# 48 instead of 32 tokens of the PEER layer computed sparsely, with packing, fetches and gate layout moved to match

## The chip, the cores and the metric

One core of a Trainium2 chip runs the whole program. The metric is the device time of one execution in microseconds (us), as a median over runs. The profiler recorded one execution more, and all rows below are from it. Its engines are TensorE (PE, with its weight loads as PEld), VectorE (DVE), ScalarE (ACT), GpSimd (POOL) and SyncE (SP); DMAs are issued by SP, POOL and ACT and share 16 DMA engines.

## The reference

Two transformer blocks on 256 tokens of width 2048, in float32. The change lies in the last layer of the first block, a PEER layer (a choice of 128 of 16384 experts for each token):

```python
def peer(h, w_q, sub_keys, expert_u, expert_v):
    q = (xt @ w_q).reshape(T, 8, 2, 128)
    s = jnp.einsum('thpd,hpnd->thpn', q, sub_keys)
    s_half, i_half = lax.top_k(s, 16)
    # the 256 sums of two halves per head, the 16 best of them, their softmax g, expert ids idx
    ...
        u = expert_u[ic]                     # 128 rows of 2048 per token
        a = jnp.einsum('cd,ced->ce', xc, u)
        w = gc * jax.nn.gelu(a)
        return jnp.einsum('ce,ced->cd', w, expert_v[ic])
```

Around it stand attention layers with their projections before, and a second block with attention and a feed-forward layer of width 8192 after. expert_u and expert_v have 16384 rows of 2048 values each, 134 MB.

## The kernel before, in words

**Pieces.** All large matrices stream through SBUF in pieces of 128 x 1024 float32 (512 KB). SP loads piece m into one of five raw buffers (load_piece) once wlo of piece m - 5 is done. ACT rounds it to float32r (split_hi: whi, three buffers), DVE subtracts that from raw (split_lo: wlo, three buffers), and PE multiplies with both. In the two PEER stages each piece has 16 matmuls (gemm_wide, L434, and wide_piece, L2008): eight with a 128 x 128 block of whi as weights, whose moving operand is the tokens' high and low part side by side (2 x TD columns), then eight with wlo and the high part alone (TD columns). TD is the number of tokens that take the dense path. peer_u and peer_v have 256 pieces each, four pieces are a unit, 64 units a stage.

**Dense and sparse tokens.** Of 256 tokens, TD = 224 go through all 16384 experts: peer_u gives all dot products, gelu is taken (gelu_store writes it to the scratch scr_a), and peer_v multiplies gelu times a gate matrix that is zero but at the chosen experts (scr_g, 16384 x TD). The gates come there by gate_scatter: 224 indirect DMAs of POOL, each adding 128 single values. NSP = 32 tokens (SETS) are sparse: for each of 32 columns an indirect DMA (gather) fetches 128 rows of 8 KB of expert_u by their ids, and DVE multiplies and sums (sparse_dot); later the same for expert_v (sparse_add). z_side spreads the sparse tokens' rows over 128 partitions first: a gain row is loaded, DVE scales (z_rows), POOL copies within SBUF (z_spread).

**The order.** walk writes one program order for all engines. After three of a unit's four pieces it calls step(), which advances each queued generator by one yield; a step is thus 1.33 pieces. The generators are routing (top 16, ranks, gates and ids in five BLOCKS, then bar), scatter (SCATTERS = 1.5 per step, a gather taking 0.8 of the credit), first_dots (the first EARLY sparse columns, after bar, with three row buffers), sparse_rest (the other columns and all of expert_v, during peer_v, with two buffers), prepare (gate times gelu, split into the moving operand of peer_v, one unit in two steps) and rows_turned. row_stream issues gather n, waits PACE steps, uses column n - lead, waits again; a gather into a buffer waits for the last use of that buffer. pack_rows moves gates and ids of the tokens 128 to 255 into the scatter's and the gather's layout by small DMAs on ACT, 16 for each half of the heads, all at one place. Each engine works its queue in order.

**Around the end of peer_u.** After unit 57 rows_turned is queued; after unit 59 steps are taken until first_dots and scatter are through, and fetch brings the first four units of scr_a and scr_g to SBUF from POOL's queue, waiting for all scatters; after unit 61 prepare is queued. peer_v starts with what prepare has made.

## Time and profile before

| | |
|---|---|
| median of 3 runs | 3144.64 us (3139.2 to 3166.8) |
| profiled execution | 3141.64 us, its span 3139.8 us |
| busy share PE, DVE, ACT, POOL | 98%, 70%, 48%, 20% |
| DMA | 723.71 MB, mean 230 GB/s |

A row of the timeline gives start, duration, engine, line, operation, output and inputs, and in brackets how long the engine was idle before it and what ended that. Equal instructions in sequence are merged ("x8"), and the next row's start tells when the engine went on. Starts within such a row are evenly spaced. Durations of neighbours overlap a little, so starts count.

### The profile page before, as it was taken

To read this page: it belongs to the slowest core of one execution; us is meant where nothing else is said; L and a number is where in the kernel's file an instruction comes from. 1 tells how busy PE (TensorE), PEld (TensorE's weight loads), DVE (VectorE), ACT (ScalarE), POOL (GpSimd) and SP (SyncE) were. 2 spreads that over 40 slices of the span, in tenths; PEclk is the share of its full clock that TensorE was granted. 3 is DMA by queue.
4 is the path that set the end of the run, shared out by engine and by line. 5 is a ranking of instruction groups with operands and counts; after the bars stand their busy time and mean duration, and the time that the engine had idled before them with its cause. 6 is when DMAs were issued, how large, how long until landed. Compare 5 with 4: busy or idle time off the path is not lost.

```text
span 3139.8 us, 44334 instructions
## 1 busy us (share of the span) xinstructions
PE 3083.5 (98%) x17208; PEld 2737.5 (87%) x17208; DVE 2192.1 (70%) x3077; ACT 1514.4 (48%) x2040; POOL 621.1 (20%) x459
## 2 busy tenths in 40 slices
PE   9899999999999899999999999999999999999998
PEld 7788899889999899999999888888888888888886
DVE  6776588889778688888886655655565655555556
ACT  5655455445444544444445544454444544444444
POOL 0010027777787321222210000000000000000000
PEclk9999999999999999999999999999999999999999
DMA  7456568888999889999986655555655666666664
GB/s 262 146 222 227 179 210 230 210 210 227 302 339 335 299 312 320 333 330 330 333 325 207 204 187 162 174 174 176 194 195 180 199 190 188 193 191 192 191 191 148
DMA packets 229074, 723.71 MB, mean 230 GB/s; under 512 B 56720, under 2 KB 65952, under 8 KB 219712
## 3 DMA queue, kind: packets, MB, share of 16 engines
q1 hardware_dynamic: 170784, 598.72, 57.9%
q0 software_dynamic: 56144, 121.98, 13.3%
q8 instruction: 136, 2.23, 0.3%
q14 instruction: 74, 0.61, 0.1%
q10 hardware_dynamic: 1936, 0.18, 0.0%
HBM read 688.01 MB, written 31.57 MB: 229 GB/s over the span
## 4 chain that ended last, share of the span: by engine, by line
PE 91%; DVE 6%; ACT 1%; issue 1%; DMA 1%; ACTq 1%; SPq 0%; DVEq 0%; POOL 0%
PE PS L1956 89%; DVE wlo L2511 2%; PE PS L2051 2%; ACT whi L2220 1%; ACTq L2373 0%; DMA M<-scr_g 0%; DVE M L2834 0%; DMA raw<-in_w_in_a 0%; DVE M L2838 0%; ACT M L2194 0%; DVE TMP L2938 0%; ACTq L2380 0%; DVE TMP L2932 0%; DVE Y L2677 0%; ACT Y L2320 0%
## 5 line engine op out<-in xcount | busy, mean ns | idle before, releaser
L2511 DVE TENSOR_TENSOR wlo<-raw,whi 128x1024 fp32r<-128x1024 f32 x1101 | 1337.6, 1222 | 635.1 <-ACT whi L2220 632.7
L2220 ACT ACTIVATE whi<-raw 128x1024 fp32r<-128x1024 f32 x1101 | 1155.5, 1058 | 961.0 <-PE PS L1956 913.1
L1956 PE MATMUL PS<-BB,whi 128*128 128x448 f32 (+1 forms) x4352 | 1018.4, 376 | 13.7 <-ACT whi L2220 10.6
L1956 PEld LDWEIGHTS PS<-BB,whi 128*128 128x128 f32 x4352 | 782.5, 189 | 94.3 <-ACT whi L2220 9.6
L1956 PE MATMUL PS<-whi,AA 128*128 128x512 f32 x3072 | 779.0, 394 | 4.4 <-DVE AA L2565 1.8
L1956 PEld LDWEIGHTS PS<-whi,AA 128*128 128x128 f32 x3072 | 570.4, 188 | 122.3 <-DVE AA L2565 2.2
L1956 PEld LDWEIGHTS PS<-BB,wlo 128*128 128x128 f32 x4352 | 576.6, 191 | 27.4 <-DVE wlo L2511 3.0
L1956 PE MATMUL PS<-BB,wlo 128*128 128x224 f32 (+1 forms) x4352 | 581.7, 276 | 0.7 <-DVE wlo L2511 0.7
L1956 PE MATMUL PS<-wlo,AA 128*128 128x512 f32 x1536 | 416.7, 389 | 0.0
L1956 PEld LDWEIGHTS PS<-wlo,AA 128*128 128x128 f32 x1536 | 288.3, 188 | 61.2
L3200 POOL DMA_INDIRECT scr_g<-M x128 | 246.4, 1925 | 259.3 <-DVE M L2920 196.2
L1956 PE MATMUL PS<-AA,whi 128*128 128x448 f32 (+1 forms) x1056 | 242.7, 371 | 10.6 <-DVE AA L2950 10.6
L1956 PEld LDWEIGHTS PS<-AA,whi 128*128 128x128 f32 (+1 forms) x1056 | 190.4, 191 | 25.8 <-DVE AA L2950 13.1
L3200 POOL DMA_INDIRECT scr_g<-PTb x96 | 177.7, 1851 | 51.6 <-issue 27.1
L3248 POOL TENSOR_TENSOR R<-R,M 128x512 f32<-128x512 f32 x4 | 5.9, 1488 | 707.7 <-ACT M L2194 707.7
L2194 ACT ACTIVATE M<-TMP 128x448 f32<-128x448 f32 x64 | 37.0, 579 | 220.9 <-DVE TMP L2938 220.9
L1956 PEld LDWEIGHTS PS<-AA,wlo 128*128 128x128 f32 (+1 forms) x1040 | 138.8, 193 | 4.2
L1956 PE MATMUL PS<-AA,wlo 128*128 128x224 f32 (+1 forms) x1040 | 140.9, 276 | 0.0
L3229 POOL DMA_DIRECT2D M<-scr_a x64 | 37.0, 578 | 362.1 <-DVE AA L2950 195.7
L2194 ACT ACTIVATE M<-PS 128x512 f32<-128x512 f32 (+1 forms) x64 | 36.5, 571 | 121.8 <-PE PS L1956 110.2
L1956 PE MATMUL PS<-whi,BB 128*128 128x512 f32 x336 | 84.4, 393 | 0.5 <-issue 0.5
L3242 POOL DMA_DIRECT2D M<-in_na_bias x8 | 4.3, 546 | 370.2 <-DVE Y L3041 370.2
(274 smaller groups left out, 1958.4 us busy)
## 6 DMA issues: line engine op xcount, KB each, us to landing
raw<-in_peer_u SPq DMA_DIRECT2D x256, 512.0 KB, 4.8
raw<-in_peer_v SPq DMA_DIRECT2D x256, 512.0 KB, 5.7
raw<-in_w_in SPq DMA_DIRECT2D x160, 512.0 KB, 3.7
raw<-in_w_up SPq DMA_DIRECT2D x128, 512.0 KB, 4.3
raw<-in_w_down SPq DMA_DIRECT2D x128, 512.0 KB, 4.3
raw<-in_w_out SPq DMA_DIRECT2D x64, 512.0 KB, 4.2
raw<-in_w_in_a SPq DMA_DIRECT2D x32, 512.0 KB, 4.6
raw<-in_peer_w_q SPq DMA_DIRECT2D x32, 512.0 KB, 4.3
```

What stands on the lines that cost most here:

```text
L1956: return e.matmul(outp, l, r, start=start, stop=stop)
L2051: last = e.transpose(banks[bank][:, 128 * n:128 * n + 128], s, ident)
L2194: e.activation(o, x, func, **kw).then_inc(sem(name), 1)
L2220: e.activation(whi[:, n % NH, :], raw[:, n % NR, :], ACT.Copy).then_inc(s_hi, 1)
L2511: e.tensor_tensor(wlo[:, n % NH, :], raw[:, n % NR, :], bf(whi[:, n % NH, :]), ALU.subtract).then_inc(s_lo, 1)
L3200: e.indirect_dma_start(out=D["scr_g"].rearrange("e (t o) -> (e t) o", o=1), out_offset=bass.IndirectOffsetOnAxis(ap=src[:, a + 4 * n_h:a + ...
L3229: e.dma_start(glt[i], D["scr_a"][n, :, :]).then_inc(sem(f"gate_fetched{i}"), 16)
L3242: e.dma_start(nbs[h % 2], D["na_bias"][h, :, :]).then_inc(sem(f"na_bias_landed{h % 2}"), 16)
L3248: e.tensor_tensor(R[:, t, c], R[:, t, c], scaled[j], ALU.add).then_inc(sem("pool_added"), 1)
```

## The change

Sixteen more tokens (80 to 95 of the second half) become sparse: SETS has a second set of 16 tokens, whose columns hold eight experts' groups instead of four. So NSP = 48 and TD = 208; there are 48 columns, gathered once for expert_u and once for expert_v. EARLY and PACE change, and with them the number of steps between gathers. pack_rows is cut into calls of four DMAs, each a step apart (packing), with 28 DMAs a half where there were 16; routing no longer waits for it. rows_turned is queued after unit 54, the first fetches after 57, prepare after 58. expert_ids permutes the row of an expert in scr_g for dense tokens, by five more small DVE operations for each block, so that fetch reads scr_g in one contiguous run of 2 x TD values for each partition instead of two of TD.

```diff
@@ -1,7 +1,7 @@
 import numpy as np
 
 NPIECE = 1024
-SETS = ((96, 32),)
+SETS = ((96, 32), (80, 16))
 NSP = sum(n for _, n in SETS)
 TD = 256 - NSP
 
@@ -53,7 +53,7 @@
 
     LEAD, LEADT, WARM_JOINT = 3, 4, 6
     BLOCKS = ((0, 0, 2), (0, 2, 4), (1, 0, 4), (1, 4, 8), (0, 4, 8))
-    SCATTERS, EARLY, PACE = 1.5, 22, ((1, 2), (2, 2))
+    SCATTERS, EARLY, PACE = 1.5, 26, ((1, 1), (1, 1, 1, 2))
     NR, NH, NST = 5, 3, 1112
 
     with ExitStack() as ctx:
@@ -154,6 +154,8 @@
         for size in (16, 8):
             if (TL - sum(n for _, n in groups)) & size:
                 groups.append((sum(n for _, n in groups), size))
+        moves = [(False, q, n, i) for q, n in groups for i in range(128 // n)]
+        moves += [(True, q, n, i) for q, n in SETS for i in range(128 // n)]
         columns = [(i, m) for i, (_, n) in enumerate(SETS) for m in range(n)]
         packs = PTb[:, 1, 512 - 2 * TL:512]
         z_all = M[:, 2048:4096]
@@ -1191,6 +1193,17 @@
                     if h == 7:
                         g_written.append(mark)
 
+            def packing(g, h0, h1, ready):
+                for _ in range(2):
+                    yield
+                for first in range(0, len(moves), 4):
+                    go("pack_rows", g, moves[first:first + 4], fresh("ACT", ready))
+                    for _ in moves[first:first + 4]:
+                        mark = landing(f"routes_landed{g}")
+                    yield
+                sp_routed[g] = mark
+                routed.append((1, h0, h1, [mark]))
+
             def routing():
                 tasks.append(scatter())
                 for t, h0, h1 in BLOCKS:
@@ -1236,14 +1249,11 @@
                     go("expert_ids", t, hs, fresh("DVE", a))
                     ready = [tg, up("DVE", "expert_ids")]
                     if t == 1:
-                        for _ in range(2):
-                            yield
-                        go("pack_rows", g, fresh("ACT", ready))
-                        for _ in range(sum(128 // n for _, n in groups) + sum(128 // n for _, n in SETS)):
-                            mark = landing(f"routes_landed{g}")
-                        sp_routed[g] = mark
-                        ready = [mark]
-                    routed.append((t, h0, h1, ready))
+                        tasks.append(packing(g, h0, h1, ready))
+                    else:
+                        routed.append((t, h0, h1, ready))
+                    yield
+                while len(sp_routed) < 2:
                     yield
                 bar.append(everyone())
 
@@ -1414,16 +1424,16 @@
                 gemm_wide("peer_u", [u], BB, nP, u_post, T=TD)
                 if u == 1:
                     sub_scores(1)
-                if u == 57:
+                if u == 54:
                     assert bar
                     tasks.append(rows_turned())
-                if u == 59:
+                if u == 57:
                     while not early or len(g_written) < 2:
                         step()
                     assert not idle
                     for n in range(4):
                         fetch(n)
-                if u == 61:
+                if u == 58:
                     tasks.append(prepare())
             while len(wB[0]) < 4 or len(turned_in) < 8:
                 step()
@@ -2361,24 +2371,22 @@
                     e.wait_ge(*mark)
                 act(gels[gi].rearrange("p (m n) -> p m n", m=2), usum[ti], ACT.Gelu_apprx_tanh, "gelu")
 
-            def pack_rows(g, ready):
+            def pack_rows(g, some, ready):
                 for mark in ready:
                     e.wait_ge(*mark)
                 rows = RG[1][:, 128 * g:128 * g + 128]
                 packed = packs[:, TL * g:TL * g + TL]
-                for q, n in groups:
-                    for i in range(128 // n):
-                        part = rows[q:q + n, 32 * (n * i // 32):32 * (n * i // 32) + 32].rearrange("p (h r) -> p h r", h=8)
+                for sparse, q, n, i in some:
+                    part = rows[q:q + n, 32 * (n * i // 32):32 * (n * i // 32) + 32]
+                    if sparse:
+                        a, m = columns.index((SETS.index((q, n)), 0)) + n // 2 * g, n * i % 32 // 2
+                        o = routes[n * i:n * i + n, :, a:a + n // 2]
+                        part = part.rearrange("p (a m) -> p a m", a=2)[:, :, m:m + n // 2]
+                    else:
                         r = n * i % 32 // 8
-                        e.dma_start(packed[n * i:n * i + n, q:q + n].rearrange("p (h r) -> p h r", h=8),
-                                    part[:, :, r:r + n // 8]).then_inc(sem(f"routes_landed{g}"), 16)
-                for j, (p0, n) in enumerate(SETS):
-                    a = columns.index((j, 0)) + n // 2 * g
-                    for i in range(128 // n):
-                        part = rows[p0:p0 + n, 32 * (n * i // 32):32 * (n * i // 32) + 32].rearrange("p (a m) -> p a m", a=2)
-                        m = n * i % 32 // 2
-                        e.dma_start(routes[n * i:n * i + n, :, a:a + n // 2], part[:, :, m:m + n // 2]
-                                    ).then_inc(sem(f"routes_landed{g}"), 16)
+                        o = packed[n * i:n * i + n, q:q + n].rearrange("p (h r) -> p h r", h=8)
+                        part = part.rearrange("p (h r) -> p h r", h=8)[:, :, r:r + n // 8]
+                    e.dma_start(o, part).then_inc(sem(f"routes_landed{g}"), 16)
 
             def sparse_gelu(ready):
                 for mark in ready:
@@ -2913,7 +2921,17 @@
                 s = slice(16 * hs.start, 16 * hs.stop)
                 a, b = idg[0][:, s], idg[1][:, s]
                 n = (128, TL)[t]
+                odd, whole, low = pij[0][:, s], pij[0].bitcast(u32)[:, s], pij[1].bitcast(u32)[:, s]
+                then(e.tensor_copy(whole, a))
+                e.wait_ge(s_vec, at[0])
+                then(e.tensor_single_scalar(low, whole, 1, ALU.bitwise_and))
+                e.wait_ge(s_vec, at[0])
+                then(e.tensor_copy(odd, low))
+                e.wait_ge(s_vec, at[0])
+                then(e.scalar_tensor_tensor(out=odd, in0=odd, scalar=-127.0, in1=b, op0=ALU.mult, op1=ALU.add))
                 then(e.scalar_tensor_tensor(out=a, in0=a, scalar=128.0, in1=b, op0=ALU.mult, op1=ALU.add))
+                e.wait_ge(s_vec, at[0])
+                then(e.tensor_tensor(a[0:n, :], a[0:n, :], odd[0:n, :], ALU.add))
                 e.wait_ge(s_vec, at[0])
                 then(e.tensor_scalar(a[0:n, :], a[0:n, :], float(TD), token[0:n, t:t + 1], ALU.mult, ALU.add))
                 e.wait_ge(s_vec, at[0])
@@ -3227,9 +3245,7 @@
                 for mark in ready:
                     e.wait_ge(*mark)
                 e.dma_start(glt[i], D["scr_a"][n, :, :]).then_inc(sem(f"gate_fetched{i}"), 16)
-                e.dma_start(gtt[i].rearrange("p (k t) -> p k t", k=2),
-                            D["scr_g"][256 * n:256 * n + 256, :].rearrange("(k p) t -> p k t", p=128)
-                            ).then_inc(sem(f"gate_fetched{i}"), 16)
+                e.dma_start(gtt[i], D["scr_g"].rearrange("(n p k) t -> n p (k t)", p=128, k=2)[n, :, :]).then_inc(sem(f"gate_fetched{i}"), 16)
 
             def load_lam(ready):
                 for mark in ready:
```

## Rows read from the trace of the kernel before

**Rows 1.** The page, busy time of each engine, share of the span, instructions.
```profile
PE 3083.5 (98%) x17208; PEld 2737.5 (87%) x17208; DVE 2192.1 (70%) x3077; ACT 1514.4 (48%) x2040; POOL 621.1 (20%) x459
```

**Rows 2.** Windows: peer_u, its crossing to peer_v, peer_v (length, busy us, clock, DMA, GB/s).
```profile
406.70:1078.00 671.30, 659.91 (x4164) 624.40 (x4163) 547.32 (x882) 341.23 (x413) 460.37 (x261) 0.99 0.90 263
1078.00:1110.40 32.40, 21.77 (x82) 18.11 (x81) 18.14 (x25) 10.23 (x15) 12.20 (x17) 0.63 0.85 301
1110.40:1752.20 641.80, 640.49 (x4078) 608.18 (x4078) 525.35 (x551) 306.20 (x357) 120.34 (x143) 1.00 0.86 307
```

**Rows 3.** Timeline of PE: 256, 224 and 32 columns for each weight load.
```profile
387.18 2.00 PE L1956 MATMUL PS<-BB,whi 128*128 128x512 f32 x8
389.02 1.12 PE L1956 MATMUL PS<-BB,wlo 128*128 128x256 f32 x8
389.97 2.00 PE L1956 MATMUL PS<-BB,whi 128*128 128x512 f32 x8
...
1401.63 1.80 PE L1956 MATMUL PS<-BB,whi 128*128 128x448 f32 x8
...
1403.27 1.05 PE L1956 MATMUL PS<-BB,wlo 128*128 128x224 f32 x8
...
1404.15 1.80 PE L1956 MATMUL PS<-BB,whi 128*128 128x448 f32 x8
...
1681.72 3.66 PE L1956 MATMUL PS<-C,M 128*128 128x32 f32 x32
1685.22 1.87 PE L1956 MATMUL PS<-BB,whi 128*128 128x448 f32 x8
```

**Rows 4.** Timeline of all engines around the first pack_rows.
```profile
593.69 7.18 ACTq L2373 DMA_DIRECT2D PTb<-M  x11
...
603.66 1.06 ACT L2220 ACTIVATE whi<-raw 128x1024 fp32r<-128x1024 f32 x1 [9.31 <-issue]
...
604.77 3.25 PE L1956 MATMUL PS<-BB,whi 128*128 128x448 f32 x8 [4.38 <-ACT whi L2220]
...
608.74 1.80 PE L1956 MATMUL PS<-BB,whi 128*128 128x448 f32 x8
```

**Rows 5.** Timeline of DVE: one small operation of expert_ids.
```profile
589.09 0.25 DVE L2918 TENSOR_SCALAR M<-M,C 96x64 f32<-96x64 f32 x1
```

**Rows 6.** Windows as in rows 2: full DMA twice, early gathers, gathers in peer_v.
```profile
204.00:246.00 42.00, 42.00 (x251) 36.71 (x250) 31.39 (x118) 25.42 (x69) 0.00 (x0) 1.00 1.02 390
...
1312.00:1324.00 12.00, 12.00 (x78) 11.41 (x78) 8.73 (x10) 5.31 (x5) 0.98 (x1) 1.00 1.02 412
...
850.00:1040.00 190.00, 190.00 (x1215) 180.62 (x1215) 151.90 (x151) 95.15 (x116) 149.75 (x84) 1.00 1.02 334
1120.00:1640.00 520.00, 519.27 (x3293) 492.91 (x3292) 441.31 (x462) 243.48 (x260) 117.38 (x140) 1.00 0.91 329
```

**Rows 7.** Timeline of DVE in the crossing: a gate waits for its fetch.
```profile
1085.35 0.62 DVE L2944 TENSOR_TENSOR M<-M 128x448 f32<-128x448 f32 x1 [3.28 <-DMA M<-scr_g]
```

**Rows 8.** Timeline of POOL: a scatter waits for a landing; last scatter, first fetch.
```profile
936.31 3.44 POOL L3200 DMA_INDIRECT scr_g<-M  x1 [0.30 <-issue]
...
943.85 1.57 POOL L3200 DMA_INDIRECT scr_g<-M  x1 [2.79 <-DMA scr_g<-M]
...
1031.22 1.96 POOL L3200 DMA_INDIRECT scr_g<-M  x1 [0.30 <-issue]
1042.37 0.64 POOL L3229 DMA_DIRECT2D M<-scr_a  x1 [9.19 <-DVE PTb L2964]
```

**Rows 9.** Timeline of POOL: z_spread's four copies, first gather behind them.
```profile
811.31 2.65 POOL L3216 DMA_DIRECT2D M<-M  x4
824.23 1.01 POOL L3221 DMA_INDIRECT M<-in_peer_u_rows,PTb  x1 [10.27 <-DMA M<-M]
```

**Rows 10.** The gathers' line, last row of its view.
```profile
DMA to landing us min/median/max: 6.9/9.1/11.1
```

**Rows 11.** The line of sparse_add: duration ns, min/median/max, first and last start.
```profile
L2979 DVE SCALAR_TENSOR_TENSOR M<-M,PTb x31: 2340/2345/2349, 1268.1 to 1670.7; 128x2048 f32<-128x2048 f32 x31
```

## Prediction

> **What bounds the kernel now.** I read the busy line first: PE is busy 98% of the span [rows 1]. Then the stages, because only two of them change. The windows show peer_u at 671.3 us with 98% PE, its crossing to peer_v at 32.4 us with the clock at 0.63 of full speed, and peer_v at 641.8 us with PE never idle [rows 2]. So in peer_v every piece costs what its matmuls cost, and in peer_u nearly so. Third, the cost of a piece: one piece starts at 1401.63 and the next at 1404.15, 2.52 us apart [rows 3], and 256 of them make 645 us. The last look is at what is nearly full beside PE. Between 1120 and 1640 DVE is busy 441.31 of 520 us, 2.14 us a piece. DMA moves 329 GB/s there and 334 GB/s during the early gathers. It moved 390 and 412 GB/s where it was evidently full [rows 6], so I take 400 as full. PE leads, but DVE is at 85% and DMA at 83%, and the change takes work from the first and gives it to the other two.
>
> **The matmuls that get shorter.** Eight matmuls of 512 columns take 389.02 - 387.18 = 1.84 us and eight of 448 take 1403.27 - 1401.63 = 1.64, so a column costs 0.39 ns [rows 3]. The whi half goes to 416 columns: 8 x 32 x 0.39 = 0.10 us less. The wlo half is another matter. Its eight matmuls of 224 columns take 0.88 us, 110 ns each; 32 matmuls of only 32 columns take 1685.22 - 1681.72 = 3.50 us, 109 ns each; at 256 columns it is 119 [rows 3]. A matmul with weights of its own thus doesn't go below 110 ns, and 224 columns are at that floor already: 208 gain nothing. A piece becomes 2.42 us, and 512 pieces save **51 us**. If the wlo half shrank too, it would be 0.05 us a piece or 26 us more; that is the other bound, and I take the floor because 32 and 224 columns show the same figure. The Trainium skill's page "TensorE: Matmul & The Clock Gate", section "Back-to-back issue gap", gives columns / 2.4 GHz + 2.5 ns for an isolated matmul, 96 ns for 224 columns and 89 for 208, which would bring about the 26 us. The trace doesn't agree, with 110 for 224; the same page's section "LDWEIGHTS" gives 107 ns for loading 128 columns of weights, which is near it.
>
> **Packing in fours.** Now 16 DMA issues at 7.18 / 11 = 0.65 us hold ACT for 9.31 us, PE stands for 4.38, and the next piece takes 3.97 us instead of 2.52, at half clock [rows 4]: 5.8 us lost, some 12 for both halves. So of ACT's block 9.31 - 4.38 = 4.9 us are covered by pieces already split. After: 28 issues or 18.3 us, spread over seven steps of 1.33 x 2.42 = 3.23 us. ACT's own work is 341.23 / 256 = 1.33 us a piece [rows 2], 1.78 a step. With four issues that makes 4.39, 1.16 too much, over seven steps 8.1, less the cover 3.2. Twice that is 6.4, so **6 us** are saved (0 if the clock falls again, 12 if all is hidden).
>
> **Five small operations for each of five blocks.** At 0.25 us [rows 5] they are 6 us of DVE in peer_u. DVE has 18% idle there [rows 2], though less while it routes; **2 us** (0 to 6).
>
> **The early gathers.** Counted through walk, bar comes in unit 34 and the last of the 26 columns in unit 55: two steps apart, 28 turns with the lead, 75 pieces. A gather is 128 rows of 8 KB, and the gelu store a quarter of a unit. A piece then moves 512 + 208/4 + 1024/2.67 = 948 KB, 0.971 MB, which at 400 GB/s is 2.43 us. Scatters come on top, 0.82 per piece. Their price is unknown: before, a piece moved 0.844 MB, 2.11 us at 400, and had 2.52 us and 0.92 scatters, and PE didn't wait [rows 6]. So a scatter takes at most 0.44 us of the DMA engines and at least nothing. A piece lies between 2.43 and 2.79 us; since DMA already reads full there (share 1.02), I take 2.65, which over 2.42 is 0.23 x 75 = **17 us** lost (1 to 28).
>
> **The crossing.** It holds 82 matmuls, five pieces, which need 12.6 us and take 32.4: 19.8 lost [rows 2], as gates wait for fetches [rows 7]. With fetch at 57 and prepare at 58 six units are split when peer_v begins, and that wait goes. What is late next is POOL. Fetches stand behind the last scatters, and counted through walk these come in three extra steps right before the fetches. Before, the last scatter started at 1031.22 [rows 8], some 10 us behind its place; 4 to 5 more at 149.75 / 84 + 0.30 = 2.1 us [rows 6, 8] make 10 to 20 us of lag. Landing takes 943.85 - 936.31 = 7.5 from the issue [rows 8], 5.5 more, and the fetch about 7 (the least of the gathers' landings [rows 10]). The first gate stands in DVE's queue five pieces or 12 us after unit 57 and holds up every wlo behind it. With 5 us of cover, 5 to 15 us are lost, with the clock some 12. Net **8 us** saved (0 to 20).
>
> **peer_v.** Gathers come three in seven steps (9.33 pieces) instead of one in four (5.33), for 70 columns instead of 42. DVE: a sparse_add of 2.35 us [rows 11] was 0.44 a piece and becomes 0.75, so 2.14 becomes 2.45 against PE's 2.42. DMA: 512 + 416/4 + 1024/3.11 = 945 KB, 0.968 MB, 2.42 us at 400 GB/s, and 2.55 while prepare fetches a unit every two steps. So three resources are equal on average, and the busy stretches are partly carried by buffers: **8 us** lost (0 to 35). That gate rows now lie in one run may spare DMA something; with DMA no longer slack I put that inside the range.
>
> **The second z_side.** It lies in peer_v now. Before, four copies took from 811.31 to 824.23 until the gather behind them could start [rows 9], 12.9 us. Eight copies add 2.65 of issue, 15.6; the gather lands 9.1 later [rows 10]; z_rows before it is about a sparse_add, 2.35. From z_rows to the first dot are 27 us. PACE puts that dot four steps, 12.9 us, behind z_rows. DVE waits 14, and wlo of every later piece stands behind it; less 5 of cover PE stands 9, and then starts at half clock. **12 us** lost (6 to 20).
>
> **A second sparse_turn** is 3.5 us of PE [rows 3], and new starts of gather streams wait a little: **6 us** (3.5 to 10).
>
> Less clearing of scr_g and narrower ACT and DVE tiles lie beside PE: nothing.
>
> **Sum.** -51 - 6 + 2 + 17 - 8 + 8 + 12 + 6 = -20. The profiled execution took 3141.64 us (its span 3139.8), between the runs' lowest and their median, so I forecast **3122 us** for the median: 0.7% less. A measurement of this kernel can hardly tell a change of under 1%, 31 us.
>
> **Rivals.** *The covers hold*: DMA and buffers carry the added traffic, fetches are in time, all terms fall to their good ends: -51 - 12 + 0 + 1 - 20 + 0 + 6 + 3.5 = -72, 3069 us. For it: PE lost nothing at 334 GB/s. Against it: no long stretch shows over 390. *Every column counts*, the wlo half too: -20 - 26, 3096 us; the 119 ns at 256 columns speak for it, 109 at 32 against. *The gather's round trip decides* (slower): with two buffers gather n waits for use n - 2, then lands, then is used, 2.35 us plus the landing. Two turns of PACE are 4.67 steps, 15.05 us. So a landing beyond 12.7 us makes DVE wait, and DVE holds PE: 35 pairs x 1 us for every us beyond. At 14.2 that is 52 us more than forecast, 3174 us, 1% slower. For it: DMA gets fuller, and landings grow; against it: 11.1 was the longest [rows 10]. *DMA is full at 360 GB/s*, between the 334 and 390 of the rows: 0.968 MB take 2.69 us, 0.27 x 245 = 66 us in peer_v, and 10 more in the early gathers: 3200 us. The Trainium skill's page "DMA: Bandwidth & Descriptors", section "Specifications", states such a limit, about 358 GB/s of HBM for a core. The stretches at 390 and 412 speak against it. *It doesn't do what it says*: ACT is held as long by fours and the crossing is no shorter, so 14 us less: 3136 us.
>
> **How the numbers follow.** Forecast 0.38 (3100 to 3140), covers hold 0.25, every column 0.10, round trip 0.16, DMA full early 0.03, no effect 0.08. Below 3113 lie the covers, nine tenths of every column and 0.11 of the forecast: 0.45 faster. Above 3176 lie DMA full early and 0.11 of the round trip: 0.14 slower. The rest, 0.41, is within 1%. The range 3066 to 3178 takes in the covers and the round trip up to its price, and leaves out its longer landings, the full DMA and the best end of the covers with the wlo half, some 0.2.
>
> **What will show it.** Pieces 2.42 us apart where PE is busy, with the wlo half still at 0.88 us, show the first term; 2.37 would make it wrong. In the early gathers PE should fall to about 91% with DMA at 390 GB/s or less. Around pack_rows ACT should show blocks of four issues and two stalls of PE of some 3 us. The crossing should have one wait of DVE for a fetch of scr_g, and peer_v one wait of DVE for the first gather of the second set. Gather landings near 9 us in peer_v keep the forecast; 13 or more bring the slower rival. A clock that falls at many small gaps, which the trace of before shows only after stops of 4 us, would make everything wrong upwards.

## The result, and the profile after

The changed kernel takes 3166.36 us (median of 20 runs, 3156.81 to 3175.5), the kernel before beside it 3157.35 (20 runs, 3139.2 to 3166.8). The ratio is 1.005, 95% interval 1.0035 to 1.0065: half a per cent slower where 0.7% faster was forecast. The profiled execution took 3167.31 us, its span 3165.5; that of before was among the quick ones of its kernel, so the spans differ by 25.7 us where the ratio means 16. Of these 25.7, 4.65 arise ahead of peer_u (it starts at 411.38, not 406.73) and 2.2 behind peer_v, where the kernels do the same. In the profiles below that start lies between 404.9 and 411.2, so such differences are chance. The two stages hold the other 18.9.

The page's busy line of the changed kernel, to be held against [rows 1]:

```profile
PE 3052.7 (96%) x17240; PEld 2747.6 (87%) x17240; DVE 2248.1 (71%) x3152; ACT 1503.9 (48%) x2040; POOL 670.5 (21%) x484
```

PE fell from 98% to 96%: it has less work and waits more. The windows show where, for peer_u up to the first gate, the crossing, and peer_v (as in [rows 2]: length, busy us of PE, PEld, DVE, ACT and POOL with the number of instructions, then the granted clock, the DMA share and GB/s):

```profile
411.40:1043.00 631.60, 598.83 (x3900) 583.67 (x3898) 523.27 (x884) 310.14 (x384) 454.06 (x247) 0.99 0.91 266
1043.00:1087.10 44.10, 42.61 (x264) 42.00 (x265) 33.05 (x42) 25.08 (x34) 5.89 (x12) 0.92 0.90 294
1087.10:1775.70 688.60, 647.32 (x4191) 633.17 (x4189) 589.16 (x609) 312.29 (x366) 182.38 (x189) 0.98 0.93 340
```

The crossing no longer stands out. peer_v is now 688.6 us long, PE is busy in 647.3 of them, and the clock is at 0.98 of full speed. What the pieces cost where nothing waits, and some of the stops of PE, its timeline shows (the number in front of the arrow is how long PE stood):

```profile
816.48 1.82 PE L1966 MATMUL PS<-BB,wlo 128*128 128x208 f32 x7 [8.87 <-DVE wlo L2519]
...
936.98 1.77 PE L1966 MATMUL PS<-BB,whi 128*128 128x416 f32 x8 [1.12 <-ACT whi L2230]
...
1044.40 1.82 PE L1966 MATMUL PS<-BB,wlo 128*128 128x208 f32 x7 [4.56 <-DVE wlo L2519]
...
1183.11 2.04 PE L1966 MATMUL PS<-BB,wlo 128*128 128x208 f32 x8 [10.72 <-DVE wlo L2519]
...
1478.68 1.15 PE L1966 MATMUL PS<-AA,wlo 128*128 128x208 f32 x8 [1.29 <-DVE wlo L2519]
...
1526.92 1.75 PE L1966 MATMUL PS<-BB,whi 128*128 128x416 f32 x4 [3.89 <-DVE BB L2968]
...
1602.95 1.70 PE L1966 MATMUL PS<-BB,whi 128*128 128x416 f32 x8
1604.49 1.04 PE L1966 MATMUL PS<-BB,wlo 128*128 128x208 f32 x8
1605.37 1.70 PE L1966 MATMUL PS<-AA,whi 128*128 128x416 f32 x8
```

The last three rows are one piece: 1605.37 - 1602.95 = 2.42 us, and the wlo half 0.88, as with 224 columns. The rest of the time is in the stops, in stretches of half clock behind some of them, and in the few other matmuls of the stages. To place it I took from the timeline the start of each of the 512 pieces in both profiles. Sixteen pieces that wait for nothing take 40.37 us before and 38.65 after, 2.523 and 2.416 each. What a stretch takes beyond that (2.416 for every kernel of 48 tokens, 2.523 for 32) is called lost here:

| pieces | what lies there | before | after |
|---|---|---|---|
| 0 to 144 | sub_scores 3.5, routing, packing | 21.8 | 19.2 |
| 144 to 160 | first z_side | 0.0 | 13.9 |
| 160 to 224 | early gathers | 0.0 | 13.6 |
| 224 to 272 | last scatters, first gate, crossing | 23.4 | 12.7 |
| 272 to 304 | second z_side | 1.0 | 17.3 |
| 304 to 480 | peer_v's gathers | 0.1 | 40.6 |
| 480 to 511 | tail of peer_v | 7.4 | 10.0 |
| sum | | 53.7 | 127.3 |

The shorter pieces bring 511 x 0.107 = 54.7 us, the losses take 73.6: 18.9 us more. In runs whose code is the same in a stretch these numbers repeat within 0.3 us in the first row, but not everywhere: the first z_side lies between 10.8 and 17.8 us in nine such profiles, and peer_v's gathers, where only something ahead of them was changed, between 32.4 and 40.6.

**The z_sides and the first gate.** Three waits of DVE, each in front of every later wlo:

```profile
812.98 2.29 DVE L2982 CUSTOM_DVE_ANT_0 M<-M 128x2048 f32<-128x2048 f32 x1 [11.38 <-DMA M<-in_peer_u_rows,PTb]
...
1042.62 0.59 DVE L2962 TENSOR_TENSOR M<-M 128x416 f32<-128x416 f32 x1 [8.78 <-DMA M<-scr_g]
...
1179.62 2.29 DVE L2982 CUSTOM_DVE_ANT_0 M<-M 128x2048 f32<-128x2048 f32 x1 [14.23 <-DMA M<-in_peer_u_rows,PTb]
```

DVE stands 11.38 us for the landing of the first gather, 8.78 for the first fetch of scr_g, and 14.23 for the first gather of the second set. They are the stops of 8.87, 4.56 and 10.72 us of PE above, and behind each the next wlo half takes 2.04 us instead of 1.04: the granted clock is 0.50 from 816.4 to 820, from 1043.8 to 1050.6 and from 1183 to 1187, the lower of its two levels, 1.2 GHz.

**peer_v's gathers.** Grouped lines of POOL between 1195 and 1600 (busy time and mean, then the idle time before, and what ended it):

```profile
L3239 POOL DMA_INDIRECT M<-in_peer_v_rows,PTb x34 | 61.0, 1794 | 88.5 <-DVE M L2997 61.7 <-DVE Y L3004 13.9 <-DVE M L2995 8.1
L3247 POOL DMA_DIRECT2D M<-scr_a x38 | 21.0, 554 | 161.0 <-DVE AA L2968 91.9 <-DVE BB L2968 69.1
```

POOL stands 161 us for expert_lo (L2968) before it can issue fetches, and the gathers are queued behind these. One such place in POOL's timeline, and the same time on DVE:

```profile
1458.76 0.54 POOL L3247 DMA_DIRECT2D M<-scr_a  x1 [7.36 <-DVE BB L2968]
1459.29 0.54 POOL L3248 DMA_DIRECT2D M<-scr_g  x1
1460.12 2.61 POOL L3239 DMA_INDIRECT M<-in_peer_v_rows,PTb  x1 [0.30 <-issue]
```

```profile
1450.58 2.35 DVE L2997 SCALAR_TENSOR_TENSOR M<-M,PTb 128x2048 f32<-128x2048 f32 x1 [0.57 <-DMA M<-in_peer_v_rows,PTb]
...
1457.88 0.58 DVE L2968 TENSOR_TENSOR BB<-M,BB 128x416 fp32r<-128x416 f32 x1
...
1468.74 2.35 DVE L2997 SCALAR_TENSOR_TENSOR M<-M,PTb 128x2048 f32<-128x2048 f32 x1 [1.35 <-DMA M<-in_peer_v_rows,PTb]
```

The sparse_add of 1450.58 frees its buffer at 1452.93. The gather that fills it again starts at 1460.12, 7.2 us later: POOL stood at the fetch, whose buffer expert_lo gave back at 1458.5. The gather then lands 8.6 us after its issue, and the sparse_add of 1468.74 waits 1.35 for it. Of the 30 gathers of expert_v's first set that refill a buffer, 12 start 3.8 to 7.2 us after the use that freed it, most of the others at once (0.3 us). The landings did not grow: the 46 gathers issued between 1195 and 1600 took 6.2 to 13.4 us from issue to landing, 9.3 in the median, where [rows 10] has 9.1. In sum between 1195 and 1600:

```profile
L2997 DVE SCALAR_TENSOR_TENSOR M<-M,PTb 128x2048 f32<-128x2048 f32 x31 | 72.8, 2348 | 11.2 <-DMA M<-in_peer_v_rows,PTb 11.2
L2982 DVE CUSTOM_DVE_ANT_0 M<-M 128x2048 f32<-128x2048 f32 x14 | 32.0, 2286 | 3.6 <-DMA M<-in_peer_u_rows,PTb 3.5
```

DVE waits 11.2 + 4.6 (the first sparse_add's own line, L2995) + 3.5 = 19.3 us for rows. It is busy 360.75 us there, and 154 pieces are split: (360.75 + 19.3) / 154 = 2.47 us a piece, against PE's 2.416. With its waits DVE is the slower of the two. That is 8 us over the 154 pieces, so the sum shows who leads and not the whole price. In the kernel before the same sum was 2.13 us (342.98 of DVE over 161 pieces), without any wait for rows.

Part of the price is the clock. The windows of pieces 304 to 480, of two stretches within them, and PE's timeline behind a stop of 1.95 us:

```profile
1222.60:1688.40 465.80, 443.43 (x2850) 433.28 (x2849) 414.35 (x418) 205.89 (x221) 138.60 (x135) 0.97 0.96 358
1275.90:1282.70 6.80, 6.46 (x23) 6.26 (x24) 4.39 (x6) 1.17 (x2) 2.08 (x3) 0.50 0.98 385
1395.30:1398.80 3.50, 3.50 (x15) 3.36 (x14) 3.46 (x7) 1.06 (x1) 0.00 (x0) 0.51 1.02 356
```

```profile
1394.38 1.19 PE L1966 MATMUL PS<-BB,wlo 128*128 128x208 f32 x8 [1.95 <-DVE wlo L2519]
1395.37 3.02 PE L1966 MATMUL PS<-BB,whi 128*128 128x416 f32 x8
```

PE is idle for 465.80 - 443.43 = 22.4 of the 40.6 us lost, and the sparse_turn takes 3.5. In five stretches, 24 us together, the granted clock is 0.50, and a whi half takes 3.02 us instead of 1.70. Four of them follow stops of 1.95 to 3.89 us; the fifth, from 1586.5, comes at the end of the sparse_turn, 32 matmuls of 32 columns, with only a stop of 0.28 us ahead of it. PE is busy 21.7 us in them, so they cost some 11 us by estimate. A stop of 1.97 us, at 1235.9, was not followed by a lower clock.

### The profile page after: what moved, and what is told of

The parts are those of the page before. It is cut to its first block, busy times and chain, and to the rows that moved or that the text cites. A ratio compares the mean times of both kernels' runs of the same rounds, so it can differ in the third digit from the quotient of the medians.

```text
span 3165.5 us, 44539 instructions
## 1 busy us (share of the span) xinstructions
PE 3052.7 (96%) x17240; PEld 2747.6 (87%) x17240; DVE 2248.1 (71%) x3152; ACT 1503.9 (48%) x2040; POOL 670.5 (21%) x484
## 4 chain that ended last, share of the span: by engine, by line
PE 67%; POOL 10%; DVE 10%; DMA 6%; issue 6%; ACT 2%; ACTq 0%; DVEq 0%; SPq 0%; POOLq 0%
PE PS L1966 65%; POOL scr_g L3218 8%; DVE wlo L2519 4%; DMA M<-in_peer_v_rows,PTb 2%; POOL M L3239 1%; PE PS L2061 1%; DMA M<-in_peer_u_rows,PTb 1%; DMA scr_g<-PTb 1%; ACT whi L2230 1%; DMA raw<-in_peer_v 1%; DMA M<-M 1%; DVE M L2997 1%; DVE M L2982 0%; DVE M L2962 0%; DVE Y L3011 0%
## 5 line engine op out<-in xcount | busy, mean ns | idle before, releaser
L1966 PE MATMUL PS<-BB,whi 128*128 128x416 f32 (+1 forms) x4352 | 984.9, 369 | 29.0 <-ACT whi L2230 18.9
L1966 PE MATMUL PS<-BB,wlo 128*128 128x208 f32 (+1 forms) x4352 | 586.1, 278 | 33.6 <-DVE wlo L2519 32.8
L1966 PE MATMUL PS<-AA,whi 128*128 128x416 f32 (+1 forms) x1056 | 227.1, 356 | 5.9 <-DVE AA L2968 5.9
L2204 ACT ACTIVATE M<-TMP 128x416 f32<-128x416 f32 x64 | 35.3, 552 | 281.2 <-DVE TMP L2956 232.7
L3218 POOL DMA_INDIRECT scr_g<-PTb x80 | 153.2, 1916 | 53.7 <-issue 22.5
L1966 PEld LDWEIGHTS PS<-AA,wlo 128*128 128x128 f32 (+1 forms) x1040 | 137.3, 192 | 12.5 <-DVE wlo L2519 11.7
L1966 PE MATMUL PS<-AA,wlo 128*128 128x208 f32 (+1 forms) x1040 | 140.2, 276 | 8.3 <-DVE wlo L2519 8.2
L2982 DVE CUSTOM_DVE_ANT_0 M<-M 128x2048 f32<-128x2048 f32 x48 | 109.8, 2287 | 33.7 <-DMA M<-in_peer_u_rows,PTb 33.3
L2997 DVE SCALAR_TENSOR_TENSOR M<-M,PTb 128x2048 f32<-128x2048 f32 x46 | 108.0, 2347 | 15.4 <-DMA M<-in_peer_v_rows,PTb 15.4
L3239 POOL DMA_INDIRECT M<-in_peer_v_rows,PTb x48 | 84.9, 1768 | 143.6 <-DVE M L2997 104.9
```

What stands on the lines that cost most here:

```text
L1966: return e.matmul(outp, l, r, start=start, stop=stop)
L2204: e.activation(o, x, func, **kw).then_inc(sem(name), 1)
L2982: e.tensor_tensor_reduce(out=x, in0=x, in1=z_all, scale=1.0, scalar=0.0, op0=ALU.mult, op1=ALU.add, accum_out=sp_dot[:, m:m + 1]).then_inc ...
L2997: last = e.scalar_tensor_tensor(out=v_sum, in0=x, scalar=w, in1=v_sum, op0=ALU.mult, op1=ALU.add)
L3218: e.indirect_dma_start(out=D["scr_g"].rearrange("e (t o) -> (e t) o", o=1), out_offset=bass.IndirectOffsetOnAxis(ap=src[:, a + 4 * n_h:a + ...
L3239: e.indirect_dma_start(out=row_bufs[b], out_offset=None, in_=(D["peer_u_rows"], D["peer_v_rows"])[table], in_offset=bass.IndirectOffsetOnA ...
```

## The experiments

One profile of each kernel, and its time, beside 3144 to 3145 us for before on the same chip (the changed kernel's own is from the comparison above, beside 3157). Where no ratio is given below, the time is that of one run. Losses by the same stretches, in us:

| kernel | 0-144 | 144-160 | 160-224 | 224-272 | 272-304 | 304-480 | 480-511 | time |
|---|---|---|---|---|---|---|---|---|
| changed kernel | 19.2 | 13.9 | 13.6 | 12.7 | 17.3 | 40.6 | 10.0 | 3166.4 |
| half_gather | 19.0 | 16.6 | 13.4 | 12.5 | 14.7 | 15.2 | 11.5 | 3142.8 |
| half_work | 19.1 | 12.9 | 13.9 | 12.4 | 14.4 | 14.7 | 11.5 | 3136.8 |
| gelu_late | 10.6 | 16.4 | 10.0 | 10.6 | 20.7 | 40.6 | 10.0 | 3156.5 |
| z_wait | 19.1 | 7.5 | 20.2 | 13.6 | 4.4 | 32.4 | 10.7 | 3146.3 |
| pace_even | 19.2 | 14.2 | 12.8 | 15.4 | 13.0 | 21.0 | 26.1 | 3156.6 |
| three_bufs | 19.0 | 16.9 | 13.6 | 12.0 | 6.3 | 22.7 | 19.7 | 3143.9 |
| z_gelu_pace | 10.7 | 3.0 | 12.3 | 15.8 | 1.1 | 30.5 | 33.4 | 3144.8 |
| fetch_late | 19.3 | 16.1 | 13.8 | 12.3 | 16.2 | 20.5 | 12.7 | 3149.6 |
| gate_late | 19.1 | 17.8 | 12.9 | 17.6 | 14.5 | 34.3 | 8.1 | 3160.0 |
| three_drain | 10.7 | 2.8 | 18.5 | 16.3 | 9.9 | 37.3 | 9.0 | 3139.8 |
| fetch_three | 19.2 | 16.5 | 12.8 | 11.6 | 9.6 | 11.5 | 19.7 | 3136.3 |
| fetch_half_gather | 19.1 | 10.8 | 12.8 | 12.1 | 15.0 | 11.6 | 11.5 | 3129.4 |
| all_48 | 10.6 | 4.7 | 17.1 | 16.0 | 1.4 | 12.1 | 11.1 | 3106.5 |
| kernel before (32 tokens) | 21.8 | 0.0 | 0.0 | 23.4 | 1.0 | 0.1 | 7.4 | 3144 |
| parts_32 | 10.9 | 0.0 | 0.9 | 17.6 | 1.0 | 1.1 | 10.0 | 3141.6 |
| parts_32_gelu | 6.1 | 10.3 | 0.9 | 10.6 | 1.0 | 1.1 | 10.0 | 3132.4 |
| all_32 | 6.0 | 0.0 | 0.9 | 7.8 | 1.0 | 1.1 | 16.3 | 3127.7 |

**half_gather** and **half_work** ask which load is too much in peer_v.

```diff
# half_gather, in gather
-                e.indirect_dma_start(out=row_bufs[b], ..., in_=(...)[table],
+                w = 2048 if table == 0 and m < EARLY + 2 else 1024
+                e.indirect_dma_start(out=row_bufs[b][:, 0:w], ...,
+                                     in_=(...)[table].rearrange("e (h t) -> (e h) t", t=w),
# half_work, in sparse_add (sparse_dot alike)
+                    h = slice(0, 1024)
-                    last = e.scalar_tensor_tensor(out=v_sum, in0=x, scalar=w, in1=v_sum, ...)
+                    last = e.scalar_tensor_tensor(out=v_sum[:, h], in0=x[:, h], scalar=w, in1=v_sum[:, h], ...)
```

> The changed kernel, but the gathers of peer_v (all but the first two) fetch half of each expert row, 4 KB instead of 8; VectorE does the same work, on stale data in the other half, so the sparse tokens' output is left wrong. Between the 272nd and the 480th piece (1128 to 1688 us) the changed kernel loses some 56 us against 2.42 us a piece, some 15 of them where the second z_side stands. Theory A, DMA is full: a piece moves 0.80 instead of 0.97 MB, ScalarE's waits for raw pieces (74.5 us between 1195 and 1600) fall under 10, the other 41 us fall under 10, and the whole is some 30 us shorter. Theory B, VectorE's load and its order decide: the loss stays within 8 us of what it is. Theory C, the gather's round trip decides: VectorE's waits for landed rows (19.3 us) go and 20 us with them, but ScalarE's waits for raw stay near 70.

> The changed kernel, but sparse_dot and sparse_add of peer_v work on 1024 instead of 2048 columns; the gathers fetch whole rows, and half of the sparse tokens' sums is left out. VectorE is relieved of some 1.1 us for each of 70 columns, 0.35 us a piece. Theory A, DMA is full: the loss of 56 us between the 272nd and the 480th piece stays within 8 us. Theory B, VectorE: it falls under 25, and the whole is 30 us shorter. Theory C, the round trip (a shorter use frees the buffer 1.1 us earlier): 8 to 15 us less.

Both take away 25 us of the 40.6, so neither A nor B as they were put; C has about the size, but DVE's waits for rows fell to 7.0 us in half_gather and rose to 34.1 in half_work. Windows of the two between 1195 and 1600, half_gather first:

```profile
1195.00:1600.00 405.00, 398.52 (x2635) 392.48 (x2634) 380.04 (x390) 191.13 (x205) 128.78 (x130) 1.00 0.89 315
```

```profile
1195.00:1600.00 405.00, 396.78 (x2617) 389.83 (x2616) 331.04 (x386) 188.94 (x204) 113.48 (x129) 1.00 0.99 380
```

With half the work DMA moves 380 GB/s and the pieces still come at nearly full pace: what DMA carries was no limit at 363 GB/s. With half the bytes DVE is busy 380 of 405 us, more than in the changed kernel, and the pieces still come: DVE's work alone was no limit either. ScalarE's waits for raw pieces were the sign that theory A went by. Its grouped line, first in the changed kernel, then in half_gather:

```profile
L2230 ACT ACTIVATE whi<-raw 128x1024 fp32r<-128x1024 f32 x154 | 163.5, 1062 | 221.2 <-PE PS L1966 116.2 <-DMA raw<-in_peer_v 74.5 <-DVE wlo L2519 29.6
```

```profile
L2230 ACT ACTIVATE whi<-raw 128x1024 fp32r<-128x1024 f32 x163 | 173.1, 1062 | 212.4 <-PE PS L1966 159.2 <-DVE wlo L2519 34.0 <-DMA raw<-in_peer_v 19.2
```

They fell from 74.5 to 19.2 us where bytes were halved, but rose to 107.9 with half the work, for the same gain. What the two have in common is that DVE's work and waits together come below 2.416 us a piece: (380.04 + 7.0) / 162 = 2.39 and (331.04 + 34.1) / 161 = 2.27. Smaller gathers land sooner (7.0 us in the median, not 9.3), shorter work gives DVE time to wait. In both PE's stops in these pieces fall to some 8 us, and the granted clock stays at full speed: 14 of the 25 us are stops, most of the rest is the clock.

**three_bufs**, **pace_even** and **fetch_late** leave bytes and work as they are and change when gathers are issued.

```diff
# three_bufs
+        row_bufs.append(M[:, 0:2048])
-                yield from sparse_dots(EARLY, NSP, (2, 3), PACE[1], start)
+                yield from sparse_dots(EARLY, NSP, (2, 3, 4), PACE[1], start)   # row_stream for expert_v alike
# pace_even
-    ... PACE = 1.5, 26, ((1, 1), (1, 1, 1, 2))
+    ... PACE = 1.5, 26, ((1, 1), (1, 1, 2))
# fetch_late, in prepare
-                            if k + 4 < 64:
-                                fetch(k + 4)
-                    yield
+                    yield
+                    if 2 <= n < 62:
+                        fetch(n + 2)
                     yield
```

> The changed kernel, but the gathers of peer_v have a third row buffer (where gelu's output lay in peer_u), so a gather is issued one turn earlier before its use. Theory round trip: VectorE's waits for landed rows (19 us between 1195 and 1600, 33 in all with the second z_side) go, and pieces 304 to 480 lose 20 us or less, not 40.6. Theory full loads: the same bytes and the same work in the same order of VectorE; the loss falls by 5 us or less.

> The changed kernel, but peer_v's gathers come every 2 and 3 steps in turn, 2.5 on average, not every 2, 2 and 3 (2.33). A piece then moves 0.945 instead of 0.968 MB on average and VectorE has some 0.05 us less to do in it. The pieces 304 to 480 lose 40.6 us in the changed kernel, 15.2 where the gathers moved half the bytes (0.17 MB a piece less) and 14.7 where VectorE worked on half the columns (0.35 us a piece less). Theory: both loads count in proportion, so a seventh of each relief brings 3 to 4 us, together some 7, less 2 or 3 because the busy stretch becomes longer: 33 to 37 lost. Rival: there is a threshold, VectorE's 2.45 us against TensorE's 2.42 a piece, and 2.40 is on its other side: under 20 lost.

> The changed kernel, but in prepare each fetch stands one step later in GpSimd's queue, not directly behind expert_lo, whose buffer it fills. Between 1195 and 1600 GpSimd stands for expert_lo before most fetches, and the next gather is queued behind the fetch. Theory queue: the gathers are issued some 3 us earlier, VectorE's waits for landed rows (19 us in that stretch) halve, and pieces 304 to 480 lose 25 to 30 us, not 40.6. Rival: the gathers wait for their own buffers (88 of GpSimd's 102 us there); the loss stays within 5 us, and gates wait for fetches that come a step later.

fetch_late moves one line past one step and halves the loss, 40.6 to 20.5. Grouped lines of DVE (the waits for rows) and POOL (the waits for expert_lo) in fetch_late, 1195 to 1600:

```profile
L2997 DVE SCALAR_TENSOR_TENSOR M<-M,PTb 128x2048 f32<-128x2048 f32 x32 | 75.1, 2347 | 4.5 <-DMA M<-in_peer_v_rows,PTb 4.4
```

```profile
L3247 POOL DMA_DIRECT2D M<-scr_a x40 | 22.2, 556 | 118.2 <-DVE AA L2968 75.0 <-DVE BB L2968 43.2
```

DVE's waits for rows fall from 19.3 to 8.8 us (4.4 here, 3.5 in the first sparse_add's line and 0.9 in the dots), POOL's for expert_lo from 161.0 to 118.2, and 3 of the 30 gathers start late where 12 did. PE's stops fall from 22.4 to 10.9 us, the time at half clock from 24 to 10. three_bufs has no waits for rows left and loses 22.7. So late gathers are a cause, and they come from POOL's queue and from having two buffers. The sum of DVE's work and waits is no price by itself: it is (372.68 + 8.8) / 159 = 2.40 us a piece in fetch_late and 370.47 / 160 = 2.32 in three_bufs, both under 2.416, and each still loses over 20. pace_even came between its two expectations, and gave 16 us back in the tail, where the sparse stream then ended too late; three_bufs gave back 10 there, as the buffer adds a turn to each of four streams.

**fetch_three** and **fetch_half_gather** ask if there is a second cause beneath.

> The changed kernel with both the fetch a step later and the third row buffer. Alone they leave 20.5 and 22.7 us lost in pieces 304 to 480, of 40.6, and either takes away VectorE's waits for landed rows (19 us to 5 and to 0). Theory one cause: both mend the late gathers and nothing else, so together they leave what one leaves, 17 to 23. Rival, two causes: the buffer covers the landing, the fetch the queue; together 5 us or less are lost.

> The changed kernel with the fetch a step later, and the gathers of peer_v (but two) moving half of each row; the sparse tokens' output is left wrong by it. Alone the one leaves 20.5 and the other 15.2 us lost in pieces 304 to 480. Theory: the late gathers are one cause and DMA's load the other, since raw pieces still land late with the fetch moved (ScalarE waits 79.8 us for them); together 5 us or less are lost. Rival: what is left is VectorE's order, above all the last expert_lo of each eight units right ahead of the group that needs it (1 to 4 us of stop in every 32 pieces, in both runs); then 10 to 15 are lost.

Both leave 11.5. In fetch_half_gather these are, piece by piece, 5.1 where the first set's sparse_turn now lies (3.50, and 1.6 in a piece at half clock right behind it; in the kernel before the sparse_turn lay in the tail) and five boundaries of 1.2 to 1.8, where a group of eight units begins and its last expert_lo is only just done. So the rival to the second is right: beneath the late gathers lies DVE's order, not DMA. The first lies between its theories: the buffer still adds 9 us to the later fetch. With both, and bytes and work as they were, 29 of the 40.6 us go, as many as with the later fetch and half the bytes.

**z_wait**, **gelu_late** and **gate_late** test the three other places.

```diff
# z_wait, end of z_side
+                for _ in range(5):
+                    yield
# gelu_late, in u_post
                     ts = up("DVE", "gelu_scaled")
+                    yield
# gate_late
-                if u == 58:
+                if u == 60:
                     tasks.append(prepare())
```

> The changed kernel, but after z_spread five steps pass before the first gather is issued, in both z_sides. Theory: the first dot stands too early in VectorE's queue, with every wlo behind it; then the stops of 8.87 us at 816 and 10.72 us at 1183 go, and with the slow restarts 20 to 25 us of the whole. Rival: the gather is only issued later too, since it comes after the five steps; VectorE then waits for it in the same way for its landing of some 9 us, and 10 us or less are gained; in addition the early columns end five steps later, and the fetches after unit 57 with them, which costs up to 10 us at the crossing.

> The changed kernel, but a unit's gelu is queued one step after its gelu_scale, not together with it. In the early gathers TensorE stops 1.12 us in every second unit, and ScalarE stands 73 of 140 us with its gelu waiting for gelu_scale on VectorE while splits are queued behind it. Theory order: with the gelu later that wait goes, the stops of 1.12 us vanish, and pieces 144 to 224 lose some 12 us less (27.5 now). Theory DMA is full there (372 GB/s): ScalarE waits for raw pieces instead, and the loss stays within 4 us.

> The changed kernel, but prepare is queued after unit 60, not 58. Theory: the stop of 4.56 us at 1044 is the first gate waiting for its fetch, with every wlo behind it; two units later the fetch has landed, and pieces 224 to 272 lose 5 to 8 us less than 12.7. Rival: with fewer units split when peer_v begins, TensorE waits for expert_lo there as it did in the kernel before (10.6 us of stops), and the loss is 15 or more.

z_wait is 20 us shorter, as expected, and 13 of them are the second z_side's (17.3 to 4.4). In the first z_side the rival holds as well: 6 us less there and 7 more in the gathers behind. Another 8 are in peer_v's gathers, with PE's stops nearly as long as in the changed kernel (21.0 us, not 22.4) and 3 us at half clock where there were 24. gelu_late is 10 us shorter, but 8.6 of it are in routing, which I had not looked for. Where 12 were expected, 3.6 came in the early gathers; the first z_side's 16.4 lies within what it shows in runs of the same code. What stopped PE every second unit there, ScalarE's timeline of the changed kernel shows:

```profile
929.50 1.06 ACT L2230 ACTIVATE whi<-raw 128x1024 fp32r<-128x1024 f32 x1 [1.48 <-DMA raw<-in_peer_u]
935.34 0.55 ACT L2204 ACTIVATE M<-TMP 128x416 f32<-128x416 f32 x1 [4.77 <-DVE TMP L2956]
935.79 1.99 ACT L2230 ACTIVATE whi<-raw 128x1024 fp32r<-128x1024 f32 x2
```

The gelu stands 4.77 us for gelu_scale, which stands behind a dot on DVE, and the next whi behind the gelu; PE stops 1.12 us at 936.98. Grouped lines of ScalarE in gelu_late, 850 to 990:

```profile
L2231 ACT ACTIVATE whi<-raw 128x1024 fp32r<-128x1024 f32 x55 | 58.1, 1056 | 38.4 <-DMA raw<-in_peer_u 29.8 <-DVE wlo L2520 5.7 <-PE PS L1967 2.5
L2205 ACT ACTIVATE M<-TMP 128x416 f32<-128x416 f32 x14 | 7.7, 551 | 21.6 <-DVE TMP L2957 21.6
```

The wait for gelu_scale fell from 73.2 to 21.6 us, and 29.8 us of waits for raw pieces came up (7.0 in the changed kernel). So there both theories hold a part. In gate_late the stop of 4.56 us is gone and the rival's stops are back, at the crossing, at half speed (PE's timeline):

```profile
1095.46 1.75 PE L1966 MATMUL PS<-AA,whi 128*128 128x416 f32 x4 [5.46 <-DVE AA L2968]
1099.13 1.41 PE L1966 MATMUL PS<-AA,whi 128*128 128x416 f32 x3 [1.91 <-DVE AA L2968]
```

**Combined kernels**, timed over several runs. z_gelu_pace joins the first three edits, three_drain the third buffer, the later gelu, the steps of the first z_side alone, and shorter last turns of a stream.

> The changed kernel with the five steps after z_spread, gelu a step later and the pace of 2 and 3 steps, all three. Theory additive: 20, 10 and some 5 us less than the changed kernel, some 3130 where it has 3166, that is 10 to 20 us below the kernel before on the same chip. Rival: the early gathers are full whatever their order, so that the gain of the later gelu and of the early z_side comes back as stops in pieces 160 to 224 (13.6 lost in the changed kernel, 20.2 with the five steps alone): within 8 us of the kernel before.

> The changed kernel with the third row buffer, gelu a step later, five steps after z_spread in the early z_side alone, and a gather stream's last turns (uses without a gather) one step each, since the third buffer adds a turn to each of four streams and the tail of peer_v lost 10 us more with it. Theory: the losses found add up: 11 us in pieces 0 to 144, 15 in 144 to 224, 13 to 272, 6 to 304, 22 to 480 and 10 in the tail, 77 us where the changed kernel loses 127 and the kernel before 54 with pieces 0.107 us longer: 512 x 2.416 + 77 = 1314 us from the first piece to the last, where before takes 1343, so 0.7 to 1.0% below the kernel before. Rival: what the sparse streams ask of DMA and VectorE stays the same, and the loss only moves, to the tail above all: within 0.3% of before.

z_gelu_pace has a ratio to before of 0.9995 (0.9976 to 1.0014): its tail loses 33.4. three_drain has 0.997 (0.9946 to 0.9994): its first sparse_turn comes on DVE right behind two adds with one piece between them, the second of which waits 3.47 us for its rows, and PE stands for it and goes on at half speed:

```profile
1555.27 7.04 PE L1972 MATMUL PS<-C,M 128*128 128x32 f32 x32 [6.53 <-DVE M L3003]
```

For both the sum of the single gains did not arrive: each moved the streams' end into the tail, or uses onto each other.

```diff
# parts_32: the changed kernel with
+SETS = ((96, 32),)
+    SCATTERS, EARLY, PACE = 1.5, 20, ((1, 2), (2, 2))
# all_48: changed kernel + fetch_late + gelu_late + z_wait
# all_32: parts_32 + fetch_late + gelu_late + three steps in z_side, EARLY 19
```

> The kernel before with 32 sparse tokens, its PACE, and what the change did beside the tokens: packing in fours, scr_g in the fetched order with the added id operations, rows_turned, fetches and prepare after units 54, 57 and 58; EARLY 20 instead of 22, so that the early columns end in time for the earlier fetches. Theory: these parts bring what the stages show, 11 us at the crossing (pieces 224 to 272 lose 23 us before and 13 in the changed kernel) and 3 to 8 in routing, and nothing is given back, since DMA and VectorE have slack with 32 tokens: 11 to 18 us less than before. Rival: they only helped because pieces were short or gathers dense; then within 5 us of before.

> The kernel with 32 sparse tokens and the parts beside them, and in addition gelu queued a step later than gelu_scale. Theory: with 48 tokens the later gelu took 8.6 us from routing, where VectorE is full; with 32 tokens pieces 0 to 144 lose 10.9 us, 3.5 of them other work of TensorE, and 3 to 5 of the rest go: 0.3 to 0.5% below the kernel before. Rival: the slack is there already with longer pieces, and nothing changes against the run without it (ratio 0.9988).

> The changed kernel with the fetch a step later, gelu a step later and five steps after z_spread in both z_sides; two row buffers, the change's pace. Theory: the losses add up from the runs of one edit: 11 us in pieces 0 to 144, 15 to 224, 14 to 272, 2 to 304, 20 to 480, 12 in the tail, 74 where the changed kernel loses 127: some 50 us below the changed kernel and 1.0% below before. Rival: steps are short at the end, as with the slower pace, and the tail takes back 15 or more: 0.5% below before or less.

> The kernel of 32 sparse tokens with the parts beside them and the later gelu, and in addition the fetch a step later, three steps after z_spread and EARLY 19. Theory: the early z_side (10.3 us lost in pieces 144 to 160) is hidden by the three steps, the fetch changes nothing since TensorE doesn't wait in peer_v there, and 8 to 10 us go: 0.8 to 0.9% below before. Rival: the steps come back at the fetches after unit 57 or in the tail; the ratio stays at 0.994.

parts_32: 0.9988 (0.9968 to 1.0007), not to be told from before by its times; its profile has 12 us less in the two stages. parts_32_gelu: 0.9942 (0.9918 to 0.9966). all_32: 0.9947 (0.9927 to 0.9966), so its times show no gain of the further edits; its profile loses 33 us where that of parts_32_gelu loses 40, and the tail took 6 back (10.0 to 16.3), as its rival said. **all_48: 0.9873 (0.9835 to 0.991)**, 3106.5 us over four runs: 1.3% below before and the best of all. The theory's sum of the single edits was 74 us lost; its profile loses 73. Its window from 1195 to 1600, and ScalarE's grouped line there:

```profile
1195.00:1600.00 405.00, 398.61 (x2637) 392.38 (x2636) 381.92 (x390) 189.87 (x204) 131.41 (x130) 1.00 0.98 382
```

```profile
L2233 ACT ACTIVATE whi<-raw 128x1024 fp32r<-128x1024 f32 x162 | 171.9, 1062 | 210.3 <-DMA raw<-in_peer_v 108.5 <-PE PS L1969 82.2 <-DVE wlo L2522 19.4
```

The sixteen more sparse tokens do pay, by some 20 us against the same care with 32, once gathers are not held up behind fetches and the z_sides have steps to land in. DVE is at 381.92 of 405 us here and DMA at 382 GB/s, both higher than in the changed kernel, and ScalarE waits longer for raw pieces than it did there (108.5 to 74.5 us), yet PE loses 12 us instead of 41: 6.4 of stops, 3.5 of sparse_turn, and no stretch at half clock.

## Why the prediction was wrong

**The step that failed** is "busy stretches are partly carried by buffers: 8 us lost (0 to 35)" in peer_v. Pieces 304 to 480 lost 40.6 us; without the first sparse_turn's 5.1, which the prediction has in a term of its own, 35.5, just past the far end of its range. The average balance it rested on was near enough: DVE was forecast at 2.45 us a piece and is busy 360.75 / 154 = 2.34. The mistake was to price the loads and not the queue. Fetch and gather share POOL's queue, a fetch waits for expert_lo, and with two row buffers that wait moves on into the gather, the landing and DVE, which then needs 2.47 us a piece. fetch_late, which changes neither bytes nor work, halves the loss, and with a third buffer beside it 29 us of it go. What is left beneath is 5.1 of sparse_turn and some 6.5 at the boundaries of groups of eight units. The rival **"the gather's round trip decides"** named the right loop and its sign, but looked for landings of 13 us or more; the median stayed at 9.3 and one of 46 was that long. The delay was ahead of the issue: its 12.7 us from a freed buffer to the next use hold a landing of 9.3, but not one that is issued 3.8 to 7.2 us late.

**A term that was missing**: the first z_side. In the kernel before nothing was lost there: with a PACE of (1, 2) and three buffers the first dot stands seven steps behind its gather. With (1, 1) it is five, DVE waits 11.38 us for the landing, and 13.9 us were lost. I had costed the second z_side, 12 us (16 measured, with DVE's wait at 14.23 where 14 was forecast), by the very mechanism, and not applied it to the first.

**A sign that came.** "A clock that falls at many small gaps" was named as what would make everything wrong upwards, and no term held it for peer_v's gathers. It fell five times there, some 11 of the 40.6 us by estimate. That the trace of before shows this only after stops of 4 us was misread: in its crossing the clock is at 0.50 from 1085.6, behind this stop (PE's timeline of before):

```profile
1086.57 1.86 PE L1956 MATMUL PS<-AA,whi 128*128 128x448 f32 x4 [3.25 <-DVE AA L2950]
```

The other terms, against the stretches:

- Shorter matmuls, -51: -54.7. The wlo half stays at 0.88 us; the rival "every column counts" falls with it.
- Packing and the id operations, -6 + 2: -2.6. The two stops of 4.38 and 4.85 us are gone; what is left in routing is mostly the gelu in ScalarE's queue, for gelu_late takes 8.6 us from it.
- Early gathers, +17: 13.6. The size was right, the reason half right: no steady pace of DMA, but a stop of 1.12 us in every second unit, which ends in part on gelu's order and in part on raw pieces.
- Crossing, -8: -10.7, with the first gate's wait where it was expected; gate_late shows the price of the other choice.
- Second sparse_turn and stream starts, +6: 7.7, from 2.6 in the tail and 5.1 in the middle.

"The covers hold" failed at the z_sides and in peer_v, "it doesn't do what it says" at the crossing. **"DMA is full at 360 GB/s"** fell with all_48's 382 GB/s over 405 us, while PE was busy 98.4% of them. The limit of some 358 GB/s of HBM for a core, which the Trainium skill's page "DMA: Bandwidth & Descriptors" states in the section "Specifications" as a stack's 716 GB/s divided by two cores, does not agree with that row; the program runs on one core, and the measurement decides.

What stays open: why three_bufs, without any wait for rows, leaves 22.7 where it leaves 11.5 with the later fetch; why all_48 with two buffers loses 12.1 in peer_v's gathers and fetch_late 20.5; why a stop of 1.97 us left the clock up and one of 1.95 did not; and how the 17 us of the early gathers in all_48 divide between DMA and order. No run parts these.

## What to carry to other kernels

When a change fills several engines to within a few per cent of the leading one, sum the busy time and the in-order waits of each engine per unit of work: an engine at 2.34 us of work and 0.13 of waits is slower than one at 2.416, though its busy share says 89%. Take this as a warning and not as the price: two kernels here stayed under 2.416 and still lost 20 us. For every queue that issues DMAs ask what the instruction ahead of each DMA waits for; one line moved past one step gave back 20 us here, halving the bytes of the gathers 25. Look for stretches of lower granted clock among small stops: they were a quarter of this loss. And price each wait of a moved step at all places where that step occurs, also where it was hidden before.

## What was not expected of the hardware

One core moved 382 GB/s over 405 us with its DMA engines busy 0.98 of the time, and TensorE was busy 98.4% of them. ScalarE's waits for raw pieces grew in the quicker kernels (74.5, then 107.9 and 108.5 us), so a growing wait for DMA is no sign of a bound by itself. Stops of 4.56 to 10.72 us were followed by a granted clock of 0.50 and a wlo half of 2.04 us; stops of 1.12 and 1.29 were not (1.77 and 1.15 us against 1.70 and 1.04). Between them it goes both ways: behind stops of 1.95, 2.63, 2.73 and 3.89 us in peer_v the clock was at 0.50 for 3.4 to 6.8 us, behind one of 1.97 it was not. It was at 0.50 behind the sparse_turn too, in the changed kernel (a stop of 0.28 us shortly ahead of it) and in fetch_half_gather (no stop in the 50 us ahead); in half_gather it was not.
